# Whole-tensor VectorE steps for the state-space matrices, a shorter scan, and extra fp32 matmuls of ones in TensorE's pauses

## The chip, the cores and the metric

The kernel runs on all 8 cores of one Trainium2 chip. The sequence of 1024 positions is cut into 8 stretches of 128, and each core computes its own stretch with a halo of 16 positions ahead of it (N1 = 144 columns). No core talks to another. The metric is the device time of the slowest core, in microseconds (us), as the median of several executions.

## The reference, cut to what matters

Two blocks follow each other. In the first, a normalised input is projected to attention heads, to the input `u` of a state-space model and to two gates; the state-space branch is then gated again by `w_glu`, the branches are merged, and an MLP follows. The second block is a chain of gated projections and is not touched.

```python
def s5_ssm(u, lam_re, lam_im, log_dt, b_re, b_im, c_re, c_im, d_skip):
    # 32 groups of 16 channels, one 64-dim complex diagonal state each
    mag = jnp.exp(lr * dt)
    ab_re, ab_im = mag * jnp.cos(li * dt), mag * jnp.sin(li * dt)
    ...
    bb_re = f_re[..., None] * br - f_im[..., None] * bi
    bb_im = f_re[..., None] * bi + f_im[..., None] * br
    bu_re = jnp.einsum('blgc,gpc->blgp', uf, bb_re)
    bu_im = jnp.einsum('blgc,gpc->blgp', uf, bb_im)
    ...
    _, _, h_re, h_im = lax.associative_scan(combine, (a_re, a_im, bu_re, bu_im), axis=1)
    y = einsum(h_re, c_re) - einsum(h_im, c_im) + d_skip * uf

z = jax.nn.gelu(s5_ssm(u, ...))
z = z * jax.nn.sigmoid(z @ w_glu[l])
merged = jax.nn.sigmoid(g_attn) * y_attn + jax.nn.sigmoid(g_ssm) * (z @ w_ssm_branch[l])
```

## The kernel before, in words

The scan is done in chunks of TAU = 8 positions. `Ar`, `Ai` hold the powers 0 to 8 of the complex poles for every pair of groups (128 partitions x 16 pairs). From them and from B and C two families of matrices are made:

- `M1r`, `M1i` [128, 16 pairs, 8 times, 16 channels]: B times the powers 7 down to 0, which bring a chunk's input to the chunk's end. `M1r` is made by VectorE (DVE) in 8 rounds of 3 instructions (L1227 to L1229), `M1i` by GpSimd (POOL) in 8 rounds of 3 (L1575 to L1577). TensorE (PE) transposes them (tiles `et`, L705), ScalarE (ACT) copies them to `ET`, and 32 pairs of matmuls with `U` (L716) give the chunk sums `v`, which ACT and DVE copy to `Vr`, `Vi` (128 chunks each) and, for the core's own 18 chunks, to `Vo`.
- `FXr`, `FXi` [128, 16, 9, 16]: C times the powers 0 to 8, made by POOL in 9 rounds of 6 instructions (L1600 to L1605). With `BBr`, `BBi` (L1608, L1611) they give the tile `kt` (L733), from which `Kt` and the block-lower-triangular `Lm` are built by 16 DMAs on the queues of SP and ACT (`shift_kernels`, semaphore `l_in`). Their powers 1 to 8 are copied by ACT to `FXg` (L1024).

DVE scans `Vr`, `Vi` over the chunks in 7 levels of 8 instructions (L1294 to L1301): at level l it works on every 2^(l+1)-th chunk, so that its operands have a stride of 2, 4, 8, ... elements. POOL meanwhile makes sums of runs of 3 own chunks (`Vs`, 12 instructions of `stepper`, L415 to L422, and then the semaphore `vs_ready`, L1624). From the scan's last chunk and `Vs` DVE steps through the own chunks (`Hs`, L1307 on) and copies them to `H` (L1319). TensorE then computes `y` from `Lm`, `U`, `FXg` and `H` (L751), transposes it (tile `z`, L760), ACT applies gelu (`Zg`), and the matmuls with `w_glu` (tiles `gl`), the SSM branch (`sb`), `w_out` (`wo`) and the MLP follow in that order.

Each engine works through its own list in program order. TensorE's order around the change is: `u`, `q`, `k`, scores `s`, `vt`, `ut`, `et`, `v`, then four times (transposed probabilities `pt`, gate tile `g`, attention `o`), `g`4, `kt`, `g`5 to `g`7, four `at` tiles, `y`, `z`, `gl`. DVE's is: normalise `XN`, `M1r`, softmax parts `soft` 0 to 3 with copies of `U`, copies of `v`, two reciprocals (`normalise`, L1258), the scan, the steps to `H`, then the evictions of `at` and of half of `y`. POOL's is: powers, `M1i`, the poles' powers for the 7 levels (L1587 to L1594), `FX`, `BB`, zeroing `Lm`, adding `kd` to `Kt` (L1618), the sums of runs. PSUM banks are handed on by semaphores: `begin(key)` waits until the last owner of a tile's banks has been evicted, `filled` waits for TensorE's tile, `freed` for an eviction, and `link` makes an engine wait for its own instruction. Weights come in 1 MB panels through 6 slots on SP's queue; a slot's next panel waits for the matmuls on the one before. `stay_warm` (L561) already fills two pauses, ahead of `fi` and `cx`, with matmuls whose result is overwritten.

Of the kernel before, what the change touches and what calls it, by code (L numbers as in the profile page):

```python
# [11 lines left out]
P = 128  # L12
# [15 lines left out]
TAU = 8  # L28
# [170 lines left out]
def hybrid_kernel(nc, io, out):  # L199
# [4 lines left out]
    with ctx:  # L204
# [37 lines left out]
        Cr, nCi = at("Cr", [P, PAIRS, C], 200.125), at("nCi", [P, PAIRS, C], 201.125)  # L242
        ct, mt = at("ct", [P, 2, PAIRS, C], 202.125), at("mt", [P, 2, PAIRS, C], 185.5)
        M1r, M1i = at("M1r", [P, PAIRS, TAU, C], 140), at("M1i", [P, PAIRS, TAU, C], 148)
        ET = at("ET", [P, PAIRS, 2, 2, NS], 124)
        Vr, Vi = at("Vr", [P, PAIRS, CH], 140), at("Vi", [P, PAIRS, CH], 148)
        FXr, FXi = at("FXr", [P, PAIRS, TAU + 1, C], 105.5), at("FXi", [P, PAIRS, TAU + 1, C], 114.5)
        tr0, tr1 = at("tr0", [P, PAIRS, CH // 2], 177.375), at("tr1", [P, PAIRS, CH // 2], 181.375)
        Vo = at("Vo", [P, OWNCH, 2, PAIRS], 102)
# [63 lines left out]
        def psum(key, n=1):  # L313
            return acc[:, W4 * BANK[key]:W4 * (BANK[key] + n)]

        def tiles(key, width):
# [23 lines left out]
            sem(n) for n in ("a_ready", "m1r_ready", "m1i_ready", "fx_ready", "kd_ready", "l_zero"))  # L340
        pow_ready, fxg_ready = sem("powers_ready"), sem("fx_grouped")
        vs_ready = sem("run_sums_ready")
# [188 lines left out]
        def _(pe):  # L531
# [12 lines left out]
            def panel(p, n=1):  # L544
                return raw[:, SLOT[p], :].rearrange("p (b m) -> p b m", m=P * n)
# [153 lines left out]

            pe.wait_ge(m1r_ready, TAU)  # L700
            pe.wait_ge(m1i_ready, TAU)
            for i in ET_ORDER:
                begin(("et", i))
                for j in range(4):
                    last = nc.tensor.transpose(psum(("et", i))[:, j * P:(j + 1) * P],  # L705
                                               (M1r, M1i)[i // 4][:, 4 * (i % 4) + j].rearrange("p t c -> p (t c)"), ident[:])
                end(last, ("et", i))
# [163 lines left out]
        def _(act):  # L871
# [146 lines left out]

            act.wait_ge(fx_ready, TAU + 1)
            Fg = FXg[:].rearrange("p (a b) m -> p a b m", b=2)  # L1020
# [124 lines left out]
        def _(dve):  # L1145
# [130 lines left out]
            filled(dve, ("et", 7))  # L1276
            for t in (Vr, Vi):
                link(nc.vector.memset(t[:, :, 0:OWNCH], 0.0))
            for i in range(1, 8, 2):
                filled(dve, ("v", i))  # L1280
                chunk_out(i, nc.vector.tensor_copy, link)
            normalise(2)
            normalise(3)
            all_freed(dve, "v", 8)

            dve.wait_ge(a_ready, 1)
            for level in range(7):
# [190 lines left out]
        def _(pool):  # L1478
# [93 lines left out]

            def m1i(t):
                ar, ai = over_c(Ar[:, TAU - 1 - t, :]), over_c(Ai[:, TAU - 1 - t, :])
                link(TT(c1, Bbi[:], ar, ALU.mult))  # L1575
                link(TT(c2, Bbr[:], ai, ALU.mult))  # L1576
                TT(M1i[:, :, t, :], c1, c2, ALU.add).then_inc(m1i_ready, 1)  # L1577
                pool.wait_ge(m1i_ready, t + 1)
# [13 lines left out]

            cmul(lam[:, 36, :], lam[:, 37, :], lam[:, 22, :], lam[:, 23, :], lam[:, 24, :], lam[:, 25, :], T1, T2)
            nc.gpsimd.tensor_copy(lam[:, 21, :], AR).then_inc(a_ready, 1)  # L1594

            filled(pool, ("u", TAU - 1))
            pool.wait_ge(xn_ready, 2)
            for n in range(TAU + 1):
                ar, ai = over_c(Ar[:, n, :]), over_c(Ai[:, n, :])
                link(TT(c1, Cr[:], ar, ALU.mult))  # L1600
                link(TT(c2, nCi[:], ai, ALU.mult))  # L1601
                link(TT(FXr[:, :, n, :], c1, c2, ALU.add))  # L1602
                link(TT(c1, nCi[:], ar, ALU.mult))  # L1603
                link(TT(c2, Cr[:], ai, ALU.mult))  # L1604
                TT(FXi[:, :, n, :], c1, c2, ALU.subtract).then_inc(fx_ready, 1)  # L1605
                pool.wait_ge(fx_ready, n + 1)
            for n, (src, dst) in enumerate(((Bbr, BBr), (Bbi, BBi))):
# [146 lines left out]
```

## Time and profile before

| | us |
|---|---|
| median of 3 runs (528.85 to 539.58) | 530.47 |
| profiled execution, its own time | 529.32 |
| its span, slowest core (core 2) | 527.4 |
| spans of all 8 cores | 525.2 to 527.4 |
| busy PE / DVE / ACT / POOL on that core | 472.1 / 215.6 / 136.9 / 131.6 |
| mean granted TensorE clock, core 2 | 0.964 |

The span runs from the first to the last instruction of a core; 1.9 us of the profiled execution's time lie around it. The granted clock is the share of TensorE's full speed: it has two levels, 0.5 (1.2 GHz) and 1 (2.4 GHz), and a value between them is a stretch with both. The name L705 is line 705 of the kernel before.

### The profile page before, as it was taken

Reading aid. Unit: us, or ns where it says so; the run is one execution under the profiler, and the core shown is the slowest. Engines: PE = TensorE matmul, PEld = TensorE weight load, DVE = VectorE, ACT = ScalarE, POOL = GpSimd, SP = SyncE. Lnnn points to the kernel's source line nnn. Section 1 sums busy time; section 2 is a strip of 40 time slices with the busy share of each in tenths; the row PEclk is TensorE's granted clock in tenths of the full one; section 3 lists DMA queues with packets and bytes.
Section 4 is the critical chain, followed back from the end, with each engine's and each line's share of the span. In section 5 each row is a group of like instructions: output and inputs, shape, how many; then the busy total and the mean of one; then the engine's idle time right before and its main releaser. Section 6 shows DMA issues by size and latency. Waiting matters only on the chain.

```text
span 527.4 us, 10283 instructions; the slowest of 8 cores (525.2 to 527.4 us)
## 1 busy us (share of the span) xinstructions
PE 472.1 (90%) x3698; PEld 445.7 (85%) x3698; DVE 215.6 (41%) x405; ACT 136.9 (26%) x273; POOL 131.6 (25%) x237
## 2 busy tenths in 40 slices
PE   1897999799709859999999999999899999999995
PEld 0776898697608859999999999999888999999994
DVE  4855598888882632124322200000654411000374
ACT  4644312686116031231010001111102112211133
POOL 2467887688886101001000000000000000000000
PEclk9898999999958988999999999999999999999998
DMA  8986037204411809963687897777368888898841
GB/s 229 299 232 176 13 132 268 81 2 160 162 79 21 215 18 288 324 231 121 226 286 246 255 401 255 266 279 250 123 223 296 303 306 296 283 353 295 283 150 40
DMA packets 24708, 111.64 MB, mean 212 GB/s; under 512 B 6507, under 2 KB 10452, under 8 KB 12500
## 3 DMA queue, kind: packets, MB, share of 16 engines
q1 hardware_dynamic: 21756, 110.01, 61.2%
q10 hardware_dynamic: 2904, 0.98, 1.4%
q8 instruction: 31, 0.51, 0.4%
q14 instruction: 17, 0.14, 0.1%
HBM read 108.65 MB, written 1.15 MB: 208 GB/s over the span
## 4 chain that ended last, share of the span: by engine, by line
PE 60%; POOL 21%; issue 6%; DVE 6%; ACT 3%; DMA 2%; POOLq 1%; DVEq 0%; SPq 0%; ACTq 0%
PE acc L553 41%; PE acc L791 12%; DMA raw<-in_panels 2%; POOL FXi L1605 2%; POOL ct L1603 2%; POOL M1i L1577 1%; POOL FXr L1602 1%; POOL ct L1600 1%; POOL ct L1604 1%; PE acc L811 1%; POOL ct L1601 1%; POOL ct L1575 1%; PE acc L751 1%; POOL ct L1576 1%; ACT FXg L1024 1%
## 5 line engine op out<-in xcount | busy, mean ns | idle before, releaser
L553 PEld LDWEIGHTS acc<-xh,raw 128*128 128x128 f32 x1280 | 149.7, 191 | 2.3 <-issue 2.3
L553 PE MATMUL acc<-xh,raw 128*128 128x128 f32 (+1 forms) x1280 | 150.7, 280 | 0.9 <-DVE xh L1358 0.9
L791 PE MATMUL acc<-HID,raw 128*128 128x144 f32 x512 | 63.2, 286 | 0.0
L791 PEld LDWEIGHTS acc<-HID,raw 128*128 128x128 f32 x512 | 62.9, 190 | 0.0
L553 PE MATMUL acc<-XN,raw 128*128 128x144 f32 x320 | 40.7, 287 | 0.0
L553 PEld LDWEIGHTS acc<-XN,raw 128*128 128x128 f32 x320 | 39.7, 190 | 0.7 <-issue 0.6
L1159 DVE RECIPROCAL RM<-MS 128x144 f32<-128x144 f32 x2 | 2.1, 1054 | 82.9 <-ACT MS L883 82.9
L1489 POOL TENSOR_TENSOR rstd<-rstd,half_neg 128x1 f32<-128x1 f32 x1 | 0.6, 563 | 119.9 <-DVE rstd L1471 119.9
L611 PE MATMUL acc<-WUH,XPH 128*128 128x512 f32 x64 | 20.4, 442 | 11.2 <-ACT WUH L909 11.2
L1489 POOL TENSOR_TENSOR lnr<-lnr,half_neg 128x1 f32<-128x1 f32 x1 | 0.6, 560 | 105.5 <-DVE lnr L1398 105.5
L611 PEld LDWEIGHTS acc<-WUH,XPH 128*128 128x128 f32 x64 | 12.8, 207 | 14.9 <-issue 12.6
L1062 ACT ACTIVATE SQ<-acc 128x288 f32<-128x288 f32 x8 | 3.3, 411 | 79.4 <-PE acc L791 58.7
L1370 DVE TENSOR_TENSOR R<-R,RH 128x288 f32<-128x288 f32 x16 | 7.7, 482 | 37.2 <-ACT R L1085 37.0
L1455 DVE TENSOR_TENSOR M<-acc,G2c 128x256 f32<-128x256 f32 x4 | 1.7, 424 | 47.7 <-PE acc L553 47.7
L1085 ACT ACTIVATE R<-acc 128x288 f32<-128x288 f32 x16 | 6.6, 410 | 51.9 <-PE acc L553 48.2
L614 PE MATMUL acc<-WUH,XPL 128*128 128x512 f32 x64 | 19.2, 427 | 0.0
L553 PE MATMUL acc<-xg,raw 128*128 128x144 f32 x128 | 16.8, 288 | 1.5 <-DVE xg L1358 1.5
L617 PE MATMUL acc<-WUL,XPH 128*128 128x512 f32 x64 | 18.0, 405 | 0.0
L553 PEld LDWEIGHTS acc<-xg,raw 128*128 128x128 f32 x128 | 16.0, 190 | 2.2 <-issue 2.2
L733 PE MATMUL acc<-FXr,BBr 128*32 128x128 f32 x32 | 2.4, 383 | 17.2 <-POOL BBi L1611 17.2
L1178 DVE TENSOR_REDUCE sqs<-sq 128x128 f32<-128x1024 f32 x8 | 15.6, 1956 | 2.2 <-ACT sq L891 2.2
L553 PE MATMUL acc<-MG,raw 128*128 128x144 f32 x128 | 16.2, 286 | 0.0
(332 smaller groups left out, 780.2 us busy)
## 6 DMA issues: line engine op xcount, KB each, us to landing
raw<-in_panels SPq DMA_DIRECT2D x94, 1024.0 KB, 6.0
xp<-in_x_strided SPq DMA_DIRECT2D x8, 512.0 KB, 11.6
XN<-in_x_window SPq DMA_DIRECT2D x1, 1088.0 KB, 9.3
raw<-in_panels SPq DMA_DIRECT2D x2, 512.0 KB, 8.6
b_scr<-brow ACTq DMA_DIRECT2D x1, 612.0 KB
xres<-in_x_window SPq DMA_DIRECT2D x1, 576.0 KB, 7.0
wst<-in_w_s SPq DMA_DIRECT2D x1, 512.0 KB, 9.7
fin<-in_final_row SPq DMA_DIRECT2D x1, 512.0 KB, 8.4
```

The source lines that it names most:

```text
L553: last = mm(tiles(key, n)[:, j, :], panel(p)[:, at_ + j * kb + k, :], x(k), start=(k == 0), stop=(k == kb - 1))
L611: mm(dst, XPH[:, t % 2, KW * h + k, :], halves(h, WUH)[:, k, :], start=(h == 0 and k == 0), stop=False)
L614: mm(dst, XPL[:, t % 2, KW * h + k, :], halves(h, WUH)[:, k, :], start=False, stop=False)
L617: last = mm(dst, XPH[:, t % 2, KW * h + k, :], halves(h, WUL)[:, k, :], start=False, stop=(h == 1 and k == KW - 1))
L751: last = mm(psum(("y", q))[32 * j:32 * j + OWNCH, o * P:(o + 1) * P], U[:, g, CH - OWNCH:CH] if n == 0 else H[:, g, :], x[:, g, :], start= ...
L791: last = mm(tiles(("fo", i), N1)[:, j, :], panel(p)[:, k, :], HID[:, BLOCKS * h + k, :], start=(h == 0 and k == 0), stop=(h == 1 and k == ...
L811: last = mm(psum(("v2", 0)), xh2[:, KW * h + k, HALO:N1], panel(p, KW)[:, k, :], start=(h == 0 and k == 0), stop=(h == 1 and k == KW - 1))
L1085: A(R[i % 2][:], tiles(("fi", i), N1), ACT.Relu).then_inc(evicted[BANK["fi", i]], 1)
L1178: nc.vector.reduce_sum(sqs[:, t % 2, :], sq[:, t % 2].rearrange("p k h -> p h k"), AX.X).then_inc(x_summed, 1)
L1370: link(TT(R[i % 2][:], R[i % 2][:], over_k(RH[:], 2, N1), ALU.mult))
L1603: link(TT(c1, nCi[:], ar, ALU.mult))
L1605: TT(FXi[:, :, n, :], c1, c2, ALU.subtract).then_inc(fx_ready, 1)
```

## The change

`M1` and the first 8 of the 9 powers of `FX` are now made by VectorE in 12 instructions on whole tensors (6 for `M1`, 6 for `FX`), each over 2048 elements a partition. POOL keeps the ninth power of `FX`. `M1` now waits for the last `u` tile, as its scratch tile lies where `XPL` lay, and POOL's ninth power waits for `M1`. The scan holds real and imaginary parts in one tensor `V`, so that a level is 4 instructions of double length; POOL prepares the signed imaginary parts `AS` for it. POOL does the sums of runs ahead of adding `kd` to `Kt`, and waits for `FX` before them. TensorE gets matmuls of `ones` with `ones` (128x128 by 128 columns, fp32): 10 ahead of the seventh `et` tile, 36 ahead of `y`, 2 and 4 ahead of the halves of `z`, 6 ahead of `gl`.

```diff
+            def ones_warm(dst, n):
+                for _ in range(n):
+                    mm(dst[:, 0:P], ones[:], ones[:], start=True, stop=True)
...
# TensorE
-            pe.wait_ge(m1r_ready, TAU)
-            pe.wait_ge(m1i_ready, TAU)
+            pe.wait_ge(m1r_ready, 1)
+            pe.wait_ge(m1i_ready, 1)
             for i in ET_ORDER:
                 begin(("et", i))
+                if i == ET_ORDER[6]:
+                    ones_warm(psum(("et", i)), 10)
...
-            pe.wait_ge(fx_ready, TAU + 1)
+            pe.wait_ge(fx_ready, 1)
             pe.wait_ge(kd_ready, 4)
             begin(("kt", 0))
...
+            begin(("y", 0))
+            ones_warm(psum(("y", 0)), 36)
             pe.wait_ge(l_in, 16 * 2 * TAU)
             pe.wait_ge(h_ready, 4)
             pe.wait_ge(fxg_ready, 4)
...
                 if f % 2 == 0:
+                    ones_warm(psum(("z", 0), 2)[:, W4 * (f // 2):W4 * (f // 2 + 1)], 2 + f)
                     freed(pe, ("y", f // 2))
...
+            begin(("gl", 0))
+            ones_warm(psum(("gl", 0)), 6)
...
# VectorE
-            for t in range(TAU):
-                ar, ai = over_c(Ar[:, TAU - 1 - t, :]), over_c(Ai[:, TAU - 1 - t, :])
-                link(TT(mt[:, 0], Bbr[:], ar, ALU.mult))
-                link(TT(mt[:, 1], Bbi[:], ai, ALU.mult))
-                TT(M1r[:, :, t, :], mt[:, 0], mt[:, 1], ALU.subtract).then_inc(m1r_ready, 1)
-                dve.wait_ge(m1r_ready, t + 1)
+            filled(dve, ("u", TAU - 1))
+            down_r, down_i = powers(Ar[:, TAU - 1::-1, :]), powers(Ai[:, TAU - 1::-1, :])
+            link(TT(M1r[:], over_tc(Bbr[:]), down_r, ALU.mult))
+            link(TT(mrt[:], over_tc(Bbi[:]), down_i, ALU.mult))
+            TT(M1r[:], M1r[:], mrt[:], ALU.subtract).then_inc(m1r_ready, 1)
+            dve.wait_ge(m1r_ready, 1)
+            link(TT(M1i[:], over_tc(Bbi[:]), down_r, ALU.mult))
+            link(TT(mrt[:], over_tc(Bbr[:]), down_i, ALU.mult))
+            TT(M1i[:], M1i[:], mrt[:], ALU.add).then_inc(m1i_ready, 1)
+            dve.wait_ge(m1i_ready, 1)
...
             normalise(2)
             normalise(3)
+            early_r, early_i = FXr[:, :, 0:TAU, :], FXi[:, :, 0:TAU, :]
+            up_r, up_i = powers(Ar[:, 0:TAU, :]), powers(Ai[:, 0:TAU, :])
+            link(TT(early_r, over_tc(Cr[:]), up_r, ALU.mult))
+            link(TT(fxt[:], over_tc(nCi[:]), up_i, ALU.mult))
+            link(TT(early_r, early_r, fxt[:], ALU.add))
+            link(TT(early_i, over_tc(nCi[:]), up_r, ALU.mult))
+            link(TT(fxt[:], over_tc(Cr[:]), up_i, ALU.mult))
+            TT(early_i, early_i, fxt[:], ALU.subtract).then_inc(fx_ready, 1)
+            dve.wait_ge(fx_ready, 1)
             all_freed(dve, "v", 8)
...
-                link(TT(t0, er, ar, ALU.mult))
-                link(TT(t1, ei, ai, ALU.mult))
-                link(TT(lr, lr, t0, ALU.add))
-                link(TT(lr, lr, t1, ALU.subtract))
-                link(TT(t0, er, ai, ALU.mult))
-                link(TT(t1, ei, ar, ALU.mult))
-                link(TT(li, li, t0, ALU.add))
-                link(TT(li, li, t1, ALU.add))
+                e, l, t = V[:, :, :, early::step], V[:, :, :, late::step], tr[:, :, :, 0:n]
+                link(TT(t, e, same, ALU.mult))
+                link(TT(l, l, t, ALU.add))
+                link(TT(t, V[:, ::-1, :, early::step], cross, ALU.mult))
+                link(TT(l, l, t, ALU.add))
...
# GpSimd
-            m1i(0)
-            m1i(1)
             for t in range(4, TAU):
                 freed(pool, ("ss", t))
             rsqrt(ssb[:, 4:8], 4, rs_ready)
-            for t in range(2, TAU):
-                m1i(t)
...
             pool.wait_ge(xn_ready, 2)
-            for n in range(TAU + 1):
+            pool.wait_ge(m1i_ready, 1)
...
             nc.gpsimd.memset(Lm[:], 0.0).then_inc(l_zero, 1)
-            freed(pool, ("kt", 0))
-            TT(Kt[:, :, 0:C], Kt[:, :, 0:C], kd[:], ALU.add).then_inc(k_ready, 1)
-
             all_freed(pool, "v", 8)
+            pool.wait_ge(fx_ready, 1)
             step = stepper(pool, TT, link, chain, pchain, Pm)
             step(Vs[:], Vo[:, 0::RUN], 1, Vo[:, 1::RUN], RUNS)
             step(Vs[:], Vs[:], 1, Vo[:, 2::RUN], RUNS)
             nc.gpsimd.memset(lam[:, 38, :], 0.0).then_inc(vs_ready, 1)
+            freed(pool, ("kt", 0))
+            TT(Kt[:, :, 0:C], Kt[:, :, 0:C], kd[:], ALU.add).then_inc(k_ready, 1)
```

ScalarE now waits for `fx_ready` and for the ninth power before it fills `FXg`; its order is otherwise unchanged.

## Rows read from the trace of the kernel before

**Rows 1.** The page's chain that ended last, shares of the span by engine.
```profile
PE 60%; POOL 21%; issue 6%; DVE 6%; ACT 3%; DMA 2%; POOLq 1%; DVEq 0%; SPq 0%; ACTq 0%
```

**Rows 2.** Timeline of TensorE: start, us, instructions, [idle before, what ended it].
```profile
105.32 0.63 PE L705 MATMUL acc<-ident,M1r 128*128 128x128 f32 x4 [3.25 <-DVE prob L1245]
...
106.67 7.38 PE L716 MATMUL acc<-U,ET 128*128 128x128 f32 x64 [0.29 <-issue]
...
159.52 0.66 PE L733 MATMUL acc<-FXr,BBr 128*32 128x128 f32 x8 [17.17 <-POOL BBi L1611]
...
162.61 12.03 PE L553 MATMUL acc<-XN,raw 128*128 128x144 f32 x96
...
174.48 8.00 PE L553 MATMUL acc<-AO,raw 128*128 128x144 f32 x64
185.90 0.63 PE L751 MATMUL acc<-Lm,U 128*18 128x128 f32 x8 [3.42 <-DVE H L1319]
...
190.62 0.41 PE L751 MATMUL acc<-Lm,U 128*18 128x128 f32 x8
190.84 0.41 PE L751 MATMUL acc<-FXg,H 128*18 128x128 f32 x8
...
197.66 6.78 PE L553 MATMUL acc<-Zg,raw 128*128 128x144 f32 x32 [1.95 <-ACT Zg L1049]
```

**Rows 3.** Timeline of VectorE, 86 to 174 us.
```profile
86.32 0.99 DVE L1245 SCALAR_TENSOR_TENSOR prob<-acc,bias 72x800 f32<-72x800 f32 x1 [0.38 <-PE acc L650]
...
118.39 0.57 DVE L1258 TENSOR_TENSOR den<-den,es 72x4 f32<-72x4 f32 x1
...
120.47 1.08 DVE L1294 TENSOR_TENSOR tr<-Vr,lam 128x880 f32<-128x880 f32 x1 [0.48 <-ACT PT L986]
121.66 1.31 DVE L1295 TENSOR_TENSOR tr<-Vi,lam 128x880 f32<-128x880 f32 x1
...
132.97 1.20 DVE L1295 TENSOR_TENSOR tr<-Vi,lam 128x448 f32<-128x448 f32 x1
...
158.13 0.27 DVE L1301 TENSOR_TENSOR Vi<-Vi,tr 128x64 f32<-128x64 f32 x1
...
163.60 0.19 DVE L1301 TENSOR_TENSOR Vi<-Vi,tr 128x16 f32<-128x16 f32 x1
173.85 0.18 DVE L1307 COPY Hs<-Vr 128x16 f32<-128x16 f32 x1 [10.07 <-POOL lam L1624]
```

**Rows 4.** Timeline of GpSimd, 103 to 174 us.
```profile
103.33 0.62 POOL L1600 TENSOR_TENSOR ct<-Cr,Ar 128x256 f32<-128x256 f32 x1 [0.27 <-issue]
...
122.17 1.27 POOL L1604 TENSOR_TENSOR ct<-Cr,Ai 128x256 f32<-128x256 f32 x1
...
155.15 0.72 POOL L1605 TENSOR_TENSOR FXi<-ct 128x256 f32<-128x256 f32 x1
...
167.58 0.59 POOL L415 TENSOR_TENSOR Pm<-Vo,lam 128x192 f32<-128x192 f32 x1
...
173.64 0.11 POOL L1624 MEMSET lam<- 128x16 f32 x1
```

**Rows 5.** Stretches of TensorE: length, busy (instructions), granted clock, DMA share, GB/s.
```profile
144.00:146.00 2.00, 0.00 (x0) 0.75 0.44 152
...
186.00:187.00 1.00, 1.00 (x24) 0.50 0.04 16
...
196.00:197.00 1.00, 0.00 (x0) 0.60 0.00 0
...
203.00:204.00 1.00, 1.00 (x10) 0.99 0.98 369
```

**Rows 6.** Timeline of ScalarE: the eviction of the last `u` tile.
```profile
71.73 0.69 ACT L914 ACTIVATE UT<-acc,ssb 128x512 f32<-128x512 f32 x1 [4.75 <-PE acc L617]
```

**Rows 7.** The page's costliest groups: a VectorE reduction whose reads are 512 bytes apart.
```profile
L1178 DVE TENSOR_REDUCE sqs<-sq 128x128 f32<-128x1024 f32 x8 | 15.6, 1956 | 2.2 <-ACT sq L891 2.2
```

**Rows 8.** Timeline of SP's queue: its half of the DMAs that fill `Lm`.
```profile
167.57 8.86 SPq L434 DMA_DIRECT2D Lm<-Kt  x8
```

More of the change, by code:

```diff
@@ L242, in hybrid_kernel @@
         Cr, nCi = at("Cr", [P, PAIRS, C], 200.125), at("nCi", [P, PAIRS, C], 201.125)
-        ct, mt = at("ct", [P, 2, PAIRS, C], 202.125), at("mt", [P, 2, PAIRS, C], 185.5)
+        ct, _ = at("ct", [P, 2, PAIRS, C], 202.125), None
         M1r, M1i = at("M1r", [P, PAIRS, TAU, C], 140), at("M1i", [P, PAIRS, TAU, C], 148)
         ET = at("ET", [P, PAIRS, 2, 2, NS], 124)
-        Vr, Vi = at("Vr", [P, PAIRS, CH], 140), at("Vi", [P, PAIRS, CH], 148)
         FXr, FXi = at("FXr", [P, PAIRS, TAU + 1, C], 105.5), at("FXi", [P, PAIRS, TAU + 1, C], 114.5)
-        tr0, tr1 = at("tr0", [P, PAIRS, CH // 2], 177.375), at("tr1", [P, PAIRS, CH // 2], 181.375)
+        mrt, fxt = at("mrt", [P, PAIRS, TAU, C], 114.5), at("fxt", [P, PAIRS, TAU, C], 56)
+        AS = at("AS", [P, 7, 2, PAIRS], 193.25)
+        V = at("V", [P, 2, PAIRS, CH], 140)
+        Vr, Vi = V[:, 0], V[:, 1]
+        tr = at("tr", [P, 2, PAIRS, CH // 2], 177.375)
         Vo = at("Vo", [P, OWNCH, 2, PAIRS], 102)
@@ L340, in hybrid_kernel @@
             sem(n) for n in ("a_ready", "m1r_ready", "m1i_ready", "fx_ready", "kd_ready", "l_zero"))
-        pow_ready, fxg_ready = sem("powers_ready"), sem("fx_grouped")
+        pow_ready, fxg_ready, fx9_ready = sem("powers_ready"), sem("fx_grouped"), sem("fx_ninth_ready")
         vs_ready = sem("run_sums_ready")
@@ L447, in over_c, with over_tc, powers @@
             return a.rearrange("p (a o) -> p a o", o=1).to_broadcast([P, PAIRS, C])
+        def over_tc(a):
+            return a.rearrange("p a (o c) -> p a o c", o=1).to_broadcast([P, PAIRS, TAU, C])
+        def powers(a):
+            return a.rearrange("p t (a o) -> p a t o", o=1).to_broadcast([P, PAIRS, TAU, C])
         VT_AT = (0, P, NKEY - P, QT_ROWS)
@@ L1017, in _ @@
                 attended(u)
-            act.wait_ge(fx_ready, TAU + 1)
+            act.wait_ge(fx_ready, 1)
+            act.wait_ge(fx9_ready, 1)
             Fg = FXg[:].rearrange("p (a b) m -> p a b m", b=2)
@@ L1276, in _ @@
             filled(dve, ("et", 7))
-            for t in (Vr, Vi):
-                link(nc.vector.memset(t[:, :, 0:OWNCH], 0.0))
+            link(nc.vector.memset(V[:, :, :, 0:OWNCH], 0.0))
             for i in range(1, 8, 2):
@@ L1290, in _ @@
                 early, late = skip * step + (1 << level) - 1, skip * step + (2 << level) - 1
-                ar, ai = (lam[:, 22 + 2 * level + i, :].rearrange("p (a o) -> p a o", o=1).to_broadcast([P, PAIRS, n]) for i in (0, 1))
-                er, ei, lr, li = (t[:, :, o::step] for o, t in ((early, Vr), (early, Vi), (late, Vr), (late, Vi)))
-                t0, t1 = tr0[:, :, 0:n], tr1[:, :, 0:n]
-                link(TT(t0, er, ar, ALU.mult))
-                link(TT(t1, ei, ai, ALU.mult))
-                link(TT(lr, lr, t0, ALU.add))
-                link(TT(lr, lr, t1, ALU.subtract))
-                link(TT(t0, er, ai, ALU.mult))
-                link(TT(t1, ei, ar, ALU.mult))
-                link(TT(li, li, t0, ALU.add))
-                link(TT(li, li, t1, ALU.add))
+                same = lam[:, 22 + 2 * level, :].rearrange("p (q a o) -> p q a o", q=1, o=1).to_broadcast([P, 2, PAIRS, n])
+                cross = AS[:, level].rearrange("p q (a o) -> p q a o", o=1).to_broadcast([P, 2, PAIRS, n])
+                e, l, t = V[:, :, :, early::step], V[:, :, :, late::step], tr[:, :, :, 0:n]
[3 more added lines that the diff above has]
+                link(TT(l, l, t, ALU.add))
             step = stepper(dve, nc.vector.tensor_tensor, link, chain, dchain, Hm)
@@ L1571, in _ @@
             pool.wait_ge(pow_ready, 1)
[L1573 to L1578, printed above, removed]
-            m1i(0)
-            m1i(1)
             for t in range(4, TAU):
@@ L1593, in _ @@
             cmul(lam[:, 36, :], lam[:, 37, :], lam[:, 22, :], lam[:, 23, :], lam[:, 24, :], lam[:, 25, :], T1, T2)
+            levels = lam[:, 22:36, :].rearrange("p (l q) a -> p l q a", q=2)
+            link(TS(AS[:, :, 0, :], levels[:, :, 1, :], -1.0, None, ALU.mult))
+            link(nc.gpsimd.tensor_copy(AS[:, :, 1, :], levels[:, :, 1, :]))
             nc.gpsimd.tensor_copy(lam[:, 21, :], AR).then_inc(a_ready, 1)
@@ L1597, in _ @@
             pool.wait_ge(xn_ready, 2)
-            for n in range(TAU + 1):
[L1599 to L1606, printed above, removed]
+            pool.wait_ge(m1i_ready, 1)
+            ar, ai = over_c(Ar[:, TAU, :]), over_c(Ai[:, TAU, :])
+            link(TT(c1, Cr[:], ar, ALU.mult))
+            link(TT(c2, nCi[:], ai, ALU.mult))
+            link(TT(FXr[:, :, TAU, :], c1, c2, ALU.add))
+            link(TT(c1, nCi[:], ar, ALU.mult))
+            link(TT(c2, Cr[:], ai, ALU.mult))
+            TT(FXi[:, :, TAU, :], c1, c2, ALU.subtract).then_inc(fx9_ready, 1)
+            pool.wait_ge(fx9_ready, 1)
             for n, (src, dst) in enumerate(((Bbr, BBr), (Bbi, BBi))):
```

## The prediction

> **What bounds the kernel now.** I began with the chain that ended last [rows 1]. TensorE carries 60% of it, but GpSimd has 21%, an engine that is busy only a quarter of the span: for about a fifth of the time the kernel hangs on GpSimd's instructions. The timeline of TensorE then shows where that matters [rows 2]. There are three pauses in the first 200 us: 3.25 us ahead of the last `et` tiles, 17.17 us ahead of `kt` (it had been free since 159.52 - 17.17 = 142.35 us), and 3.42 us ahead of `y`, which begins at 185.90. From `gl` on TensorE hardly stops, so whatever `y` gains the end of the kernel gains.
>
> What `y` waits for last is `H` [rows 2]. Going back on VectorE, the step to `H` starts at 173.85 after 10.07 us of idleness ended by GpSimd's L1624 [rows 3]; the scan itself was done at 163.60 + 0.19 = 163.79. GpSimd is late because it makes `FX` in 54 instructions from 103.33 to 155.87 and comes to the sums of runs only at 167.58, after `kt` [rows 4]. So before the change the order is: `FX` on GpSimd, `kt`, sums of runs, steps to `H`, `y`.
>
> The clock is the last thing I read [rows 5]. It falls from 1 to 0.5 in the pause ahead of `kt`, is at 0.5 as `y` begins, and falls again around 196 us, in the thinly filled stretch of the transposes between `y` and `gl`; it is back only at 203. At full clock two rounds of 8 `y` matmuls are 0.22 us apart, so the 128 of them need 16 x 0.22 = 3.5 us; they took 191.25 - 185.90 = 5.35. `gl`'s 32 took 6.78 us, where 64 of the same shape took 8.00 at full clock, so 4.0 [rows 2]. The two low stretches thus cost 1.9 and 2.8 us.
>
> **The change part by part.** All is measured against the profiled execution: span 527.4, time 529.32, 1.15 us under the median of 530.47.
>
> *Rate of VectorE.* Alone on its memory, an 880-element instruction takes 1.08 us and one of 16 takes 0.19, so (1.08 - 0.19) / 864 = 1.03 ns an element and 0.17 us fixed; the next linked one starts 0.11 us later [rows 3]. A 2048-element instruction over rows of 16 neighbours, which no row shows, is then 0.17 + 2.11 + 0.11 = 2.39 us, six of them 14.3 us. From below, no two-input fp32 row runs under 1.03 ns; from above, the 1.7 ns of the strided rows below would make each 3.8 us.
>
> *M1.* It starts when the last `u` tile is done, 71.7 us [rows 6], and ends at 71.7 + 14.3 = 86.0. The old `M1r` ended at 86.32 - 0.38 = 85.94, and the first softmax step waited for scores until 86.32 [rows 3]. So `M1` costs and gains nothing here: what is late next, the softmax parts in VectorE's queue and the `et` bank that the third of them frees, stays where it was. GpSimd loses its 24 `M1i` instructions and reaches the poles' powers some 16 us sooner; they then have to share with `M1`, and are needed only by the scan.
>
> *Ten matmuls ahead of the seventh `et`.* They stand behind `begin`, so they run after the pause of 3.25 us, not in it: 64 matmuls of 128 columns take 7.38 us, 0.115 each, so TensorE is 1.15 us later from there on [rows 2]. VectorE's copies of `v` had hardly waited, and I take 0 for them. TensorE comes to `kt` at 143.5.
>
> *FX.* VectorE's two adds ahead of it took 0.57 us each for 4 elements where a free one of 16 takes 0.19 [rows 3]; GpSimd's `FX` held them up, and it is idle then. So `FX` starts at 119.99 (120.47 less its 0.48 of waiting) less 0.75, at 119.25, and is ready at 133.6, ahead of TensorE's 143.5. The pause of 17.17 us goes altogether. After `kt` (64 small matmuls, 1.8 us), 12.03 and 8.00 us follow [rows 2], so TensorE reaches `y` at 165.3 and its 36 matmuls of ones end at 165.3 + 4.1 = 169.4.
>
> *The scan.* It starts 13.2 us later than now, at 133.7, since `FX` stands ahead of it. Its elements stay, its instructions halve from 56 to 28. Level 0 (stride 8 bytes) runs at 1.03 ns. From level 1 on rows are dearer: the 64-element one takes 0.27, so (0.27 - 0.19) / 48 = 1.7 ns an element, and the reduction with strides of 512 bytes (1.956 - 0.17) / 1024 = 1.7 ns [rows 3, 7]. For the 448-element one, stride 16 bytes, 1.03 ns would give 0.63 and 1.7 ns 0.92; with GpSimd beside it, it shows 1.20, and level 0 gained only 0.23 from GpSimd (1.31 against 1.08). So I take 1.7 ns from level 1 on. The seven levels have 1760, 896, 448, 224, 128, 64 and 32 elements: 4 x (2.09 + 1.79 + 1.03 + 0.65 + 0.49 + 0.38 + 0.32) = 27.0 us. With 1.03 ns everywhere it would be 22.4. GpSimd's 12 instructions of the sums and the one on `Kt` now run beside it; at 0 to 0.23 us each they add 0 to 3.0, I take 1.4, as most are a third of the size of the ones in that row. The scan ends at 133.7 + 28.4 = 162.1.
>
> The Trainium skill ("SBUF — State Buffer", section "Door 1: The DMA port swizzle") states that accesses run at full rate within a 16-byte line and pay for each new line. By that, level 0 would be free and all later ones dear; the 64-element row agrees with it.
>
> *Sums of runs and `y`.* GpSimd has its 12 instructions done long before 162.1 (6.1 us alone [rows 4]; at one for each VectorE instruction by about 154), so the wait of 10.07 us goes, and what is late next is the scan. From `Hs` to `y` took 185.90 - 173.85 = 12.05 us, unchanged. `y` starts at 162.2 + 12.05 = 174.3, 11.6 us sooner. That is 4.9 us after the 36 matmuls end, longer than the pause after which the clock was at 0.5 now: they hide in the wait and cost nothing, but I expect `y` at the low clock again, and no gain of the 1.9.
>
> *`Lm`.* `Kt` is added at about 155, the 8 DMAs of each queue take 8.9 us to issue [rows 8], and land by 168: hidden behind `H`. ScalarE's gates 6 and 7 and the panels `sb` are queued behind these DMAs as now, and sooner.
>
> *`z` and `gl`.* The 2 + 4 + 6 matmuls (1.4 us) fit in TensorE's waits there. Either the clock holds and 2.8 us are gained, or it falls as now: 0. I take 1.3, the middle, as no row shows a stretch filled so little.
>
> **Sum:** 11.6 + 1.3 = 12.9 less 0.3 for a `v` copy that may come late: 12.6 us. 529.32 - 12.6 = 516.7, and 1.15 for the median: about 518.
>
> **The rivals.** (a) *The strides cost nothing by themselves,* and only GpSimd's traffic made the rows dear. The scan then ends near 157, `H` is in at 169.4, level with the end of the 36 matmuls, and `y` runs at full clock: 16.4 + 1.9 + 1.3 = 19.6 us, 511. For it: every 448-element row has GpSimd beside it. Against: the 64- and 32-element rows and the reduction.
>
> (b) *GpSimd starves and `Lm` takes the place of `H`.* A 256-element instruction of GpSimd takes 0.62 us, and 1.27 beside a long one of VectorE [rows 4]: it gets in once per VectorE instruction. VectorE's are twice as long now. If the 12 sums, each waiting for its turn, end only in the scan's late levels, `Kt` comes at 162, `Lm` at 175 to 178, and `y` 1 to 4 us later than forecast: 521. Against: 12 turns are over after level 2, at 154. It decides from `Kt` later than 161.
> The Trainium skill ("GPSIMD Engine Reference", section "8. Key points") speaks for it: GpSimd shares its memory interfaces with VectorE and contends with instructions that have two inputs in SBUF, which all 40 new ones are. The doubled time of L1604 agrees.
>
> (c) *The whole-tensor instructions run at the strided rate,* because one operand repeats each value 16 times and jumps between pairs. At 3.8 us, `M1` ends at 94.5 and pushes the softmax, `et` and `v` by 8.5 us, `FX` takes 8.5 more, and `y` starts at 174.3 + 17 = 191.3: 5.4 us slower than now, 536. It decides from 2.39 + 11.6 / 12 = 3.4 us an instruction. Against it: the old rounds have the same operands in shorter pieces.
>
> (d) *The change does less than it says:* the ones fill no pause that matters (`et` after it, `y` too short), the clock falls as before, and `M1` or the `v` copies slip by a microsecond or two. Gain 9 us, 521.5.
>
> **How the numbers follow.** Forecast (gain 10.5 to 15.5, 515 to 520) 0.55; (a) 0.15; (b) 0.1; (c) 0.05; (d) 0.15. About 2% (10.6 us) is what a measurement of this kernel can tell from no change, so faster takes 0.92 of the forecast and (a): 0.65; within 2% are (b), (d), part of (c): 0.32; slower 0.03. The range has to reach (a) and (b): 510 to 523. The forecast's own is 515 to 520.
>
> **What would show it.** `M1` in 6 VectorE instructions of 2.3 us ending at 86; `kt` without a pause at 143 to 144; `FX` ready at 133 to 134; level 1 of the scan at 1.7 us each; GpSimd's L1624 counterpart at about 154; `y` at 174 with VectorE's `H` as its releaser and a pause of about 5 us after the ones; the clock at 0.5 at its start. The prediction fails if the 2048-element instructions are above 2.6 us, if level 1 is at 1.2, or if `y` is released by a DMA.

## The result, and the profile after

The changed kernel took **543.35 us** (median of 5 runs, 537.36 to 573.16) against 529.53 for the kernel before beside it: ratio 1.0274 [1.0238, 1.031], 2.7% slower. The forecast was 518, with a range of 510 to 523. On three later occasions the same file gave medians of 522.41, 521.5 and 537.7. Both kinds of answer have to be explained, and the view that does it is the one by core.

Span and mean granted clock of each core, profiled execution of the changed kernel (537.36 us, span 535.7):

```profile
core 0: 519.4 us, clock 0.977
...
core 5: 511.8 us, clock 0.996
core 6: 535.7 us, clock 0.931
core 7: 535.5 us, clock 0.929
```

Cores 0 to 5 end at 511.8 to 519.4 us, where the kernel before ended at 525.2 to 527.4. Cores 6 and 7 end at 535.5 or more, at a lower mean clock. All 7 executions of that comparison had such a pair of neighbours (0-1, 2-3, 4-5 or 6-7) with a mean clock near 0.93 or lower, and it always set the time. The other cores of those executions never passed 519.4. I call a pair under 0.945 a low pair. The ratios below leave out executions that a low pair made long, except the 1.0274 above, as the change had no others there; those of g4 and h2 still hold one each (533.76 and 527.16 us) and would be 0.999 and 0.986 without it.

**On a core outside the low pair** the change did nearly what was forecast. Core 5 of the same execution, VectorE's timeline: `M1`, `FX` and the scan (start, length, instruction, idle before it):

```profile
69.27 2.29 DVE L1249 TENSOR_TENSOR M1r<-Bbr,Ar 128x2048 f32<-128x2048 f32 x1 [2.95 <-PE acc L631]
...
81.25 2.29 DVE L1255 TENSOR_TENSOR M1i<-M1i,mrt 128x2048 f32<-128x2048 f32 x1
...
129.79 2.29 DVE L1316 TENSOR_TENSOR FXi<-FXi,fxt 128x2048 f32<-128x2048 f32 x1
132.81 2.21 DVE L1328 TENSOR_TENSOR tr<-V,lam 128x1760 f32<-128x1760 f32 x1 [0.72 <-ACT AO L1014]
...
139.51 2.00 DVE L1331 TENSOR_TENSOR V<-V,tr 128x1760 f32<-128x1760 f32 x1
141.62 1.87 DVE L1328 TENSOR_TENSOR tr<-V,lam 128x896 f32<-128x896 f32 x1
...
153.55 0.98 DVE L1331 TENSOR_TENSOR V<-V,tr 128x448 f32<-128x448 f32 x1
...
159.27 0.26 DVE L1328 TENSOR_TENSOR tr<-V,lam 128x64 f32<-128x64 f32 x1
...
161.73 0.22 DVE L1331 TENSOR_TENSOR V<-V,tr 128x32 f32<-128x32 f32 x1
```

The scan ends at 161.95 (forecast 162.1). Level 0 has 1760 elements in 2.0 to 2.2 us and level 1 half as many in 1.9 to 2.0. GpSimd worked beside both; the last 448-element instruction ran after GpSimd had stopped at 151.5, and its 0.98 us are still (0.98 - 0.17) / 448 = 1.8 ns an element: the dearer strided rate from level 1 on. GpSimd's sums, same core:

```profile
135.41 2.16 POOL L423 TENSOR_TENSOR Pm<-Pm,Vo 128x192 f32<-128x192 f32 x1
...
150.34 0.11 POOL L1645 MEMSET lam<- 128x16 f32 x1
150.46 1.06 POOL L1647 TENSOR_TENSOR Kt<-Kt,kd 32x256 f32<-32x256 f32 x1
```

They are done at 150.4 instead of 173.64 [rows 4], and nobody waits for them. TensorE's timeline on that core answers to [rows 2]:

```profile
103.35 2.47 PE L575 MATMUL acc<-ones 128*128 128x128 f32 x20 [3.06 <-DVE prob L1271]
...
142.07 0.43 PE L749 MATMUL acc<-FXr,BBr 128*32 128x128 f32 x8
...
163.66 8.20 PE L575 MATMUL acc<-ones 128*128 128x128 f32 x72
174.15 0.41 PE L769 MATMUL acc<-Lm,U 128*18 128x128 f32 x8 [2.29 <-DVE H L1349]
...
182.24 1.60 PE L575 MATMUL acc<-ones 128*128 128x128 f32 x12
184.26 4.21 PE L562 MATMUL acc<-Zg,raw 128*128 128x144 f32 x32 [0.41 <-ACT Zg L1071]
```

The pause of 17.17 us ahead of `kt` is gone, `y` begins at 174.15 (forecast 174.3), released by `H`, and `gl` takes 4.21 us where it took 6.78. Core 5 is the earliest of the six: on the others `y` began at 175.05 to 180.62. The counts are twice those of the code, 20 for 10 and 72 for 36: an fp32 matmul is two instructions in these rows.

The clock in `y` differs among these six cores, though the pause ahead of it was 2.2 to 2.4 us on all of them. On cores 1, 2 and 5 it stayed at 1. On cores 0, 3 and 4 it fell to 0.5 within 1 us of `y`'s start and stayed there for about 3 us. Core 4, where `y` began at 175.05 after a pause of 2.31 us:

```profile
175.00:176.00 1.00, 0.95 (x32) 0.87 0.00 0
176.00:177.00 1.00, 1.00 (x27) 0.50 0.07 16
```

**On the low pair** there is a third level of the clock. Stretches of core 6 (length, busy, granted clock, DMA share, GB/s):

```profile
104.00:108.00 4.00, 4.00 (x19) 0.50 0.00 2
110.00:114.00 4.00, 4.00 (x38) 1.00 0.00 0
114.00:116.00 2.00, 2.00 (x19) 0.95 0.00 0
116.00:118.00 2.00, 2.00 (x20) 0.81 0.02 4
160.00:180.00 20.00, 20.00 (x141) 0.81 0.67 160
240.00:276.00 36.00, 35.92 (x243) 0.81 0.57 172
276.00:280.00 4.00, 4.00 (x32) 0.93 0.70 207
280.00:284.00 4.00, 4.00 (x35) 1.00 0.83 258
```

From about 115 to about 277 us the clock is at 0.81, with TensorE busy the whole time, and then at 1 again. [rows 5] knew only 0.5 and 1. TensorE and VectorE of core 6 around `y`:

```profile
175.97 9.78 PE L575 MATMUL acc<-ones 128*128 128x128 f32 x72
185.68 0.46 PE L769 MATMUL acc<-Lm,U 128*18 128x128 f32 x8
```
```profile
175.55 1.71 DVE L1349 COPY H<-Hs 64x288 f32<-64x288 f32 x4 [0.17 <-DVE Hs L425]
```

`H` is ready at 175.55 + 1.71 = 177.26, and `y` begins at 185.68. TensorE, late by its clock, reached the place at 175.97 and then worked off ones for 9.8 us, 8.4 of them with `y`'s inputs ready (`Lm`'s last DMA had been issued at 166.1, and these took 4 to 5 us to land). The same holds on the low cores of e2 (core 4) and h3 (core 6), two of the runs below: `H` was ready 6.2 and 8.4 us before `y` began. The page of the profile agrees: the chain that ended last hangs on TensorE for 90% and on GpSimd for nothing, against 60% and 21% [rows 1].

```profile
PE 90%; DVE 4%; DMA 2%; issue 1%; ACT 1%; SPq 0%; DVEq 0%; POOLq 0%; ACTq 0%
```

### The profile page after: what moved, and what is told of

It is laid out like the page before. It is cut to its first block, busy times and chain, and to the rows that moved or that the text cites. A ratio compares the mean times of both kernels' runs of the same rounds, so it can differ in the third digit from the quotient of the medians.

```text
span 535.7 us, 10299 instructions; the slowest of 8 cores (511.8 to 535.7 us)
## 1 busy us (share of the span) xinstructions
PE 508.5 (95%) x3814; PEld 481.4 (90%) x3814; DVE 216.0 (40%) x364; ACT 137.5 (26%) x273; POOL 96.6 (18%) x167
## 3 DMA queue, kind: packets, MB, share of 16 engines
HBM read 108.65 MB, written 1.15 MB: 205 GB/s over the span
## 4 chain that ended last, share of the span: by engine, by line
PE 90%; DVE 4%; DMA 2%; issue 1%; ACT 1%; SPq 0%; DVEq 0%; POOLq 0%; ACTq 0%
PE acc L562 52%; PE acc L812 12%; PE acc L575 3%; PE acc L625 3%; PE acc L628 3%; PE acc L631 2%; DMA raw<-in_panels 2%; PE acc L592 1%; PE acc L732 1%; PE acc L699 1%; PE acc L832 1%; PE acc L570 1%; PE acc L769 1%; DVE sqs L1200 1%; PE acc L655 1%
## 5 line engine op out<-in xcount | busy, mean ns | idle before, releaser
L562 PEld LDWEIGHTS acc<-xh,raw 128*128 128x128 f32 x1280 | 155.5, 197 | 1.0 <-issue 0.9
L562 PE MATMUL acc<-xh,raw 128*128 128x128 f32 (+1 forms) x1280 | 156.2, 287 | 0.1
L562 PE MATMUL acc<-XN,raw 128*128 128x144 f32 x320 | 47.3, 316 | 0.0
L562 PEld LDWEIGHTS acc<-XN,raw 128*128 128x128 f32 x320 | 46.1, 216 | 0.8 <-issue 0.8
L625 PEld LDWEIGHTS acc<-WUH,XPH 128*128 128x128 f32 x64 | 12.6, 202 | 15.0 <-issue 12.7
L575 PE MATMUL acc<-ones 128*128 128x128 f32 x116 | 18.5, 331 | 3.1 <-DVE prob L1271 3.1
L575 PEld LDWEIGHTS acc<-ones 128*128 128x128 f32 x116 | 17.5, 241 | 3.6 <-issue 3.5
L562 PE MATMUL acc<-MG,raw 128*128 128x144 f32 x128 | 19.4, 322 | 0.0
L562 PEld LDWEIGHTS acc<-MG,raw 128*128 128x128 f32 x128 | 19.1, 223 | 0.0
```

The lines of the kernel that those rows point to most:

```text
L562: last = mm(tiles(key, n)[:, j, :], panel(p)[:, at_ + j * kb + k, :], x(k), start=(k == 0), stop=(k == kb - 1))
L575: mm(dst[:, 0:P], ones[:], ones[:], start=True, stop=True)
L625: mm(dst, XPH[:, t % 2, KW * h + k, :], halves(h, WUH)[:, k, :], start=(h == 0 and k == 0), stop=False)
```

## The experiments

The theories. **A:** the matmuls of ones themselves bring the 0.81 stretches on, by making TensorE's load denser. **R:** the stretches belong to the chip and the hour, and come to every kernel. Independently of these, an accounting of what each part is worth where no pair is low. Sixteen kernels ran, each beside the kernel before on the same chip. The executions with a low pair differ in number by chance or by cause, and their share is counted by itself.

**First chip: the parts.** e1 is the change with every `ones_warm` call left out, e2 leaves out one group, e3 keeps only that one:

```diff
-                if i == ET_ORDER[6]:
-                    ones_warm(psum(("et", i)), 10)
```

e4 puts all four groups into the kernel before.

> The changed kernel without any matmul of ones. Theory A (the matmuls of ones bring the third clock level, 0.81, on pairs of cores): every core ends near 514 to 517 us, no stretch at 0.81, ratio to the kernel before about 0.975. Theory B (the rework does it, since TensorE no longer pauses for 17 us at 142 us): pairs of cores still at 0.81 from about 116 us, spans 535 to 542, ratio 1.02 to 1.03.

> The changed kernel without the 10 matmuls of ones ahead of the seventh et tile; those ahead of y, z and gl stay. Theory A1 (the 10 at 104 us are what starts it, as the clock falls to 0.81 some 10 us behind them): no 0.81 anywhere, cores at 510 to 515, ratio 0.97. Theory A2 (any of the groups does it): pairs of cores at 0.81 from about 175 us on, spans up to 530, ratio about 1.0. Theory B: as the changed kernel, 1.02 to 1.03.

> The changed kernel with only the 10 matmuls of ones ahead of the seventh et tile. Theory A1: pairs of cores at 0.81 from about 116 us, as in the changed kernel, ratio 1.02 to 1.03. Theory A2: the same from these alone. If the ones ahead of y are needed: no 0.81, ratio 0.975.

> The kernel before with all four groups of matmuls of ones and nothing else of the change. Theory A: pairs of cores at 0.81 although GpSimd still makes FX and TensorE still pauses ahead of kt; the pause may end it, then the cost is less than in the changed kernel, ratio 1.005 to 1.03. Theory B: no 0.81, 1.15 us later at kt is hidden by GpSimd, y at the full clock or 0.7 us later: ratio 0.995 to 1.002.

Measured: e1 522.26 us, ratio 0.9807 [0.976, 0.9853], a low pair in 2 of 5 executions. e2 541.36 us, low in 5 of 6; the one other execution took 519.91. e3 525.81 us, 0.9869 [0.9813, 0.9924], low in 2 of 6. e4 549.37 us, low in 9 of 12, and 1.0061 [1.0022, 1.01] in the rest. The kernel before was low in 7 of 15. So the rework is a gain without any ones, the ones alone on the old kernel are a small loss, and the `et` group, where it stands alone, costs: with it (e3) the slower core of a normal pair ended at 520.6 (median), without it (e1) at 517.8. Beside the other groups it doesn't show: 517.0 in the change, 517.8 in e2. Theory B of these expectations, that the rework brings the low pairs, can't be the whole cause, as the kernel before has them too. On e4 the ones held `y`'s clock, yet moved its start from 185.90 to 190.91, since they fill more than the pause of 3.42 us:

```profile
182.78 8.20 PE L566 MATMUL acc<-ones 128*128 128x128 f32 x72
190.91 0.41 PE L760 MATMUL acc<-Lm,U 128*18 128x128 f32 x8
```

Without ones `y` starts at half clock after a long pause, as on e1, core 3, where its first rounds of 8 follow at 0.43 us instead of 0.22:

```profile
176.03 0.63 PE L765 MATMUL acc<-Lm,U 128*18 128x128 f32 x8 [11.17 <-DVE H L1342]
176.41 0.68 PE L765 MATMUL acc<-FXg,H 128*18 128x128 f32 x8
176.83 0.68 PE L765 MATMUL acc<-Lm,U 128*18 128x128 f32 x8
```

In e2's profile the pair 4-5 went to 0.81 at 126 us, 45 us before its first matmul of ones (171.39 on core 4); in e4's, core 2 did so at 127, well ahead of `y`. Theory A in its plain form, the ones ahead of `y` set it off, falls by that; a subtler one (a share over many executions) does not.

**Second chip: again, and the late groups one by one.** f3 keeps only the 36 matmuls ahead of `y`, f4 only those around `z` and `gl`.

> The changed kernel once more, beside the kernels below on one chip, to count in how many executions a pair of cores runs a stretch at 0.81. Theory A (ones raise the share of such executions): nearly every execution has one, median 535 to 545, ratio 1.01 to 1.03. Theory R (the share is the chip's luck of that hour and hits all kernels alike): as often as the kernel before on this chip, undisturbed executions near 518 to 520, ratio 0.98.

> The rework without any matmul of ones, again. Theory A: a low pair no more often than in the kernel before on this chip (0.15 of the pairs so far), ratio 0.98. Theory R: as often as the changed kernel beside it.

> The rework with only the 36 matmuls of ones ahead of y. Theory A-y (the long burst in the pause ahead of y is what counts): low pairs in 0.3 to 0.4 of all pairs, ratio about 1.02. Theory A-z (the short ones between y and gl count): low pairs as rarely as without any, ratio 0.98, with y at full clock on some cores.

> The rework with only the 2, 4 and 6 matmuls of ones between y and gl. Theory A-y: low pairs in about 0.15 of all pairs as without ones, undisturbed cores 2 us sooner than the rework alone as gl keeps the full clock, ratio 0.975 to 0.98. Theory A-z: low pairs in 0.3 to 0.4, ratio about 1.02.

| kernel | median us | ratio | low |
|---|---|---|---|
| f1, the change | 522.41 | 0.9847 [0.9817, 0.9877] | 2 of 6 |
| f2, rework, no ones | 521.69 | 0.9853 [0.9831, 0.9874] | 1 of 5 |
| f3, ones at `y` only | 519.24 | 0.9815 [0.9795, 0.9836] | 1 of 5 |
| f4, ones at `z`, `gl` only | 535.59 | 0.984 [0.9818, 0.9862] | 4 of 6 |
| before | 529.04 | | 3 of 11 |

The change takes 1.5% less here, by the same file that took 2.7% more. All its ones together bring nothing over f2. Each late group by itself takes the slower core of a normal pair from 517.5 to 516.2, a gain of 1.3 us. That the `et` group gives it back in the change (517.55) is likely but not shown: on the first chip e2, which has both late groups and not `et`'s, stood at 517.8, like e1. f4 has no ones ahead of `y`, and yet its slowest core ended at 539.8 to 540.6 us in three of its four low executions (528.2 in the fourth).

**Third chip: data and scan.** g2 takes the 36 matmuls ahead of `y` with real operands in place of ones and leaves the other groups out; g4 has the rework without ones, but the old scan of 56 instructions.

```diff
-            ones_warm(psum(("y", 0)), 36)
+            panel_in(pe, PANEL["gl", 0])
+            for i in range(36):
+                mm(psum(("y", 0))[:, 0:P], panel(PANEL["gl", 0])[:, i % BLOCKS, :], AO[:, i % QG, 0:P], start=True, stop=True)
```

> The changed kernel a third time. So far it had a pair at 0.81 in 7 of 7 executions of its own comparison and in 2 of 6 of the next. Theory A (the ones make it likelier): in more of its executions than in the two kernels without ones beside it, median 530 to 543. Theory R (the share belongs to the chip and the hour): as often as the kernel before here. Undisturbed executions 519 to 523 by both.

> The rework with 36 matmuls ahead of y that read a w_glu panel and the attention output instead of ones. Theory A-current (the load on the supply counts, and ones load it less than varied data): low pairs more often than with ones, in nearly every execution, 535 to 545. Theory R: as often as the kernels beside it, undisturbed executions at 518 to 521 with y at the full clock.

> The rework without ones and with the scan's 56 instructions of before. By the sum of the prediction the 28 halved instructions save 28 x 0.27 = 7.5 us: the scan ends 6 to 8 us later than with the new one, y starts at about 182, ratio 0.992 to 0.995 against 0.98 to 0.985 of the rework. If the strided elements were all of the scan's cost, it would be the same as the rework within 1 us.

> The rework without ones a third time. Theory A: a low pair as seldom as in the kernel before, ratio 0.98 to 0.985. Theory R: as often as the changed kernel. By both, an execution with a low pair ends at 530 to 535, some 5 to 8 us sooner than the changed kernel's, as no ones stand in TensorE's way ahead of y.

Measured: g1 521.5 us, 0.9841 [0.9813, 0.9869], low in 2 of 6. g2 521.41 us, 0.9839 [0.9814, 0.9865], low in 0 of 5. g4 529.07 us, 0.9996 [0.9973, 1.002], low in 4 of 13. g5 522.23 us, 0.9858 [0.9834, 0.9882], low in 1 of 6. The kernel before: low in 7 of 17. Real operands ahead of `y` brought no more low pairs (0 of 5) than ones there (f3, on another chip, 1 of 5). And without the merged scan the whole rework changes nothing that can be measured, where I had expected 0.992 to 0.995: the old scan, started behind `FX` (136.15 us on this core, 120.47 in [rows 3]), takes in this order what the pause gave. Its level 0, g4, core 7:

```profile
136.15 1.29 DVE L1321 TENSOR_TENSOR tr<-V,lam 128x880 f32<-128x880 f32 x1 [0.72 <-ACT AO L1007]
137.55 1.08 DVE L1322 TENSOR_TENSOR tr<-V,lam 128x880 f32<-128x880 f32 x1
```

Its slower cores ended at 525.2, against 517.3 to 518.3 with the merged scan: 7 to 8 us from that alone.

**Third chip, later: the dose.** h1 doubles every group of ones, h2 has none, h3 is the change, h4 has 16 at `y` and no others.

> The changed kernel with every group of ones doubled (20, 72, 4 to 12 and 12 matmuls in place of 10, 36, 2 to 6 and 6). Both theories agree on cores at full clock: the first group adds 10 x 0.23 = 2.3 us, the second 36 x 0.23 = 8.2 us less the 2.3 us that TensorE still stood before y, the last two some 2 to 4 us, so about 10 to 12 us more than the changed kernel, 530 to 533 us and a ratio of about 1.005 where no pair is at 0.81. They differ on the pairs at 0.81. Theory A (the ones make these stretches likelier): most executions have one, above all beside the kernel without ones on the same chip. Theory R (the share belongs to the chip and the hour): the same share as the three other kernels and the kernel before, one in five to one in two.

> The rework without any ones once more, the lower end of the dose. 521 to 522 us, ratio 0.981 to 0.986 where no pair is at 0.81. Theory A: one execution in five with such a pair, as in its three runs so far (4 of 16), and clearly fewer than both kernels with ones beside it. Theory R: the same share as theirs.

> The changed kernel a fourth time, on whatever chip this is. 519.4 to 523 us and a ratio of 0.984 where no pair is at 0.81, 534 to 544 where one is. Theory A: a share of such executions between the rework without ones and the doubled ones. Theory R: the same as theirs and as that of the kernel before.

> The rework with 16 matmuls of ones ahead of y alone (36 in the change, none elsewhere): 3.7 us at full clock in a pause of about 10. If fewer ones hold the clock as well, y starts at full clock and the time is that of 36 there, 518.6 to 520 us, ratio 0.981, and a core at 0.81 loses about 5 us less; if they do not, y starts at half clock as in the rework, and the ratio is that of the rework, 0.983 to 0.986.

| kernel | median us | ratio | low | others, us |
|---|---|---|---|---|
| h1, ones doubled | 552.8 | | 6 of 7 | 532.04 |
| h3, the change | 537.7 | | 6 of 8 | 519.19, 521.95 |
| h4, 16 ones at `y` | 521.43 | 0.9849 [0.9826, 0.9872] | 0 of 5 | |
| h2, no ones | 521.79 | 0.9873 [0.9832, 0.9915] | 1 of 6 | 521.16 to 522.08 |
| before | 529.29 | | 5 of 11 | 528.44 to 529.29 |

This time the share follows the dose among the changed kernels: 12 of 15 with all groups against 1 of 11 with 16 ones or none. But the kernel before, which has no ones, stood at 5 of 11 beside them. Sixteen ones didn't hold `y`'s clock (a pause of 7.61 us remained on core 0), and gained nothing over none. The doubled kernel's stretch lies elsewhere. Core 2 of h1:

```profile
196.00:200.00 4.00, 4.00 (x35) 1.00 0.95 261
200.00:204.00 4.00, 2.23 (x14) 0.89 0.95 303
204.00:208.00 4.00, 4.00 (x21) 0.55 0.99 338
...
356.00:360.00 4.00, 4.00 (x29) 0.81 0.52 193
360.00:364.00 4.00, 4.00 (x33) 0.94 0.55 213
364.00:368.00 4.00, 4.00 (x35) 1.00 0.75 268
```

It begins near 202 us on cores 2, 3, 6 and 7 within the same 2 us, and ends near 361: 160 us again.

**All executions together.** With all groups of ones, or all but `et`'s (the change, h1, e2, e4): low in 37 of 52. With one group or fewer ones (e3, f3, f4, g2, h4): 7 of 27. Without extra matmuls (e1, f2, g5, h2, g4, the kernel before): 32 of 94, of which the rework 5 of 22, g4 4 of 13 and the kernel before 23 of 59. A split of 37 of 52 against 39 of 121 hardly comes by chance if executions are independent, but that isn't known, the grouping was made afterwards, and the change itself stood at 7 of 7, 2 of 6, 2 of 6 and 6 of 8, the second 6 and the 8 on one chip. On the occasions of 2 of 6 the kernel before was at 3 of 11 and 7 of 17. So A is supported by the sum and by the last occasion, and not by the two before it; R alone hardly accounts for 12 of 15 beside 1 of 11, nor A alone for the kernel before. What starts a stretch isn't settled.

## Why the prediction was wrong

**The step that failed** is the sum's basis: "All is measured against the profiled execution", one execution whose cores all ran at 0.5 or 1. A core at 0.81 was put at nothing, and the change had a low pair in all 7 executions of its comparison. Such a pair is enough to miss the range: in the rework without any ones the five executions with one took 527.16 to 535.01 us. Why there were 7 of 7 here and 2 of 6 twice later stays open.

On such a core a second step fails, "they hide in the wait and cost nothing", of the 36 matmuls ahead of `y`. TensorE is late and `H` is not, so the ones have nothing to hide in: 8.4 us on core 6. The rest of that core's loss is the slower work itself. Over all executions with a low pair and no core's mean clock under 0.9, the slowest core of the change ended at 532.8 to 543.2 us (16 executions, median 536.7), that of the rework without ones at 525.5 to 533.4 (5, median 530.9). The exposed ones are the likely cause of these 6 us, as the pause ahead of `y` can take in part of a low core's delay when it isn't filled. It isn't shown: no low execution of the rework was profiled, and f4 reached 540 without ones ahead of `y`. Where in f4 the stretches lay isn't known.

Had all pairs been normal, the time would have been 519 to 523, inside the range. How often a pair is low decides the median, and the prediction had no term for it.

The Trainium skill ("TensorE: Matmul & The Clock Gate", section "Seeing it yourself") states a peak-current limiter that takes a whole die to 13/16 of the clock once three of its cores run dense matmuls, and holds it while the load lasts. The level agrees with the 0.81 of core 6. The extent doesn't, and the measurement decides: here one pair of a die (6-7) had a mean clock of 0.93 and the other (4-5) one of 0.986 and 0.996 in the same work, and the stretch ended after some 160 us with TensorE as busy as before. The Trainium skill also says there that operands of ones don't trip it; e2's onset lies ahead of the ones, and here the measurement leaves open whether they matter by their number.

**Step by step, on normal cores.** Times of single instructions are those of core 5.

- *Rate of VectorE, `M1`, `FX`:* 2.29 us and a start every 2.40, forecast 2.39. `M1` began 2.4 us sooner than I said, when TensorE's fp32 group was done, and `FX` was ready at 129.79 + 2.29 = 132.1, forecast 133.6. Right on this core. On core 0 `FX` began 6.5 us later than here, at 124.38, for the reason below.
- *Ten matmuls ahead of `et`:* mis-sized. I took 0.115 us, the spacing of a row, for a matmul; it is that of an instruction, and an fp32 matmul has two. They take 2.47 us at full clock, forecast 1.15. The clock fell in the pause ahead of them on most cores, and there they took 3.95 to 4.61. The 0 for the copies of `v` failed with it. In the kernel before VectorE waited 0.17 us ahead of the first copy; on core 0 of the change it waited 3.29 and 1.09 us for TensorE, and `FX`, scan and `H` follow the copies in its queue.

```profile
107.01 4.61 PE L575 MATMUL acc<-ones 128*128 128x128 f32 x20 [3.30 <-DVE prob L1271]
```
```profile
113.48 0.54 DVE L1303 MEMSET V<- 128x576 f32 x1 [3.29 <-PE acc L721]
115.12 0.61 DVE L405 COPY V<-acc 64x440 f32<-64x440 f32 x1 [1.09 <-PE acc L732]
```

- *The scan:* 161.95 - 132.81 = 29.1 us, forecast 27.0 + 1.4 = 28.4. Level 1 at 1.87 to 2.01 us, forecast 1.79 + 0.11. Right, and g4 shows that the execution time gains nothing without the merging.
- *Sums of runs:* `Kt`'s add began at 150.5, about one sum per VectorE instruction, forecast 155. `y` waited for `H`. Right.
- *36 matmuls ahead of `y`:* 8.2 us, forecast 4.1, for the same reason of two instructions. That left a pause of 2.3 us and not 4.9. `y` then ran at full clock (0.22 us per round) on three of six normal cores, against my "I expect `y` at the low clock again"; on the other three the clock fell during `y`. On a low core the longer group adds to the loss.
- *`z` and `gl`:* `gl` took 4.21 us for 6.78, so the whole 2.6 came, forecast 1.3 for both together. The clock was at 1 there on all six normal cores, also where it had fallen in `y`.
- *The sum:* 12.6 us forecast. Where no pair was low, 1.5 to 1.6% of 529, about 8 us, came. The forecast was worked out for one core, 11.6 us at `y`. In the profiles `y` began at 183.84 to 186.60 before (8 cores, median 184.7), at 174.15 to 180.62 in the change (6 normal cores, median 177.2), and at 172.28 to 177.65 in e1 without ones (8 cores, median 175.4): 7.5 us sooner with ones and 9.3 without. Behind `y` the ones win this back: the median normal core of the change ended 11.1 us sooner than before, at 514.7 for 525.85. But the kernel ends with its slowest core, and core 0 of the change, `y` at 180.62, ended at 519.4 for 527.4: 8.0 us. Over all executions the change's median normal core ended 0.6 to 1.4 us before that of the rework without ones on each of the four occasions, but the time of its executions was at most 0.2% shorter, which lies inside the intervals.

**The rivals.** (a), strides free: no, 448 elements with GpSimd idle still took 1.8 ns each. (b), GpSimd starving: it took turns as the rival said, 2.1 us each, but was done at 151.5, long before 161. (c), slow whole-tensor instructions: no, 2.29 us; that the time came near its 536 is chance. (d), a gain of 9 us: nearest to what executions without a low pair show, and in part for its own reasons, the ones that stand after the pause ahead of `et` and late copies of `v`. None of the rivals was a core at a clock that the profile before didn't show.

## What to carry to other kernels

Work put into a pause is free only while the pause is there, on every core and at each clock seen; price it also on the core where TensorE is the late one. The kernel ends with its slowest core, so filler that gains a microsecond on the median core can bring the execution nothing. Here the rework of `M1`, `FX` and scan gave the whole gain: 0.9807 to 0.9873 without any ones on four occasions, 0.9815 against 0.9853 beside it with ones at `y` alone, on the one occasion measured. With a low pair it took 527 to 535 us without ones, and the change 534 to 545, once 573. If such stretches can come, time a change on several occasions before its sign is believed.

## What the runs showed of the hardware that was not expected

- A level of 0.81 of the granted clock, beside 0.5 and 1, on pairs of neighbouring cores for some 160 us, also without extra matmuls (32 of 94 executions). Its onset was at 113 to 127 us in four profiles and at 202 in h1, there on two pairs at once. Where a core had one stretch, it ended 5 to 12 us after the slowest core outside the pair in the rework without ones, and 11 to 26 us after it in the change.
- An fp32 matmul of 128x128x128 is two instructions in the rows and costs 0.23 us at full clock, 0.46 at half.
- After the same pause of 3.06 us the clock was at 1 on core 5 and at 0.50 on core 6. Ahead of `y` pauses of 2.2 to 2.4 us left it at 1 as `y` began, yet on three of six cores it fell within 1 us of that; after 3.13 us (f3, core 3) it was down from the start.
- A two-input VectorE instruction over elements 16 bytes apart took 1.87 to 2.01 us for 896 of them, about as long as one over 1760 elements 8 bytes apart (2.00 to 2.21), both with GpSimd at work; 448 elements 32 bytes apart took 0.97 us with GpSimd idle. GpSimd was let in about once per such instruction: most of its 96- and 192-element operations took 1.7 to 2.2 us there, against 0.4 to 0.6 when VectorE was idle.
